# Up and down units of an MLP taken in turn, and six more up units by seven block products

### What does this kernel compute?

```python
x = x + g_a * (mixed @ w_out)
h2 = rms_norm(x, norm_mlp) * (1.0 + sc_m) + sh_m
x = x + g_m * (jnp.square(jax.nn.relu(h2 @ w_up)) @ w_down)
```

### Which lines change?

The order of the MLP's units becomes up i, down i-2, up i+1, down i-1, for i from 2 on. All up units from 3 on, 13 in place of 7, use the seven products. The four sums of such a unit's weights are made one unit sooner: in the slots of the seven-product unit before it (for the first, in up 2 and down 0), into four `tmp` tiles in place of two. Of its seven pieces, five are split in the unit before it, and the last two (S3, S4) in its own first slot. The raw tile is given back to the loads after the three pieces that are read from it.

```diff
-    for g in range(1, 8):
-        out += [("up", 2 * g), ("up", 2 * g + 1), ("dn", 2 * g - 2), ("dn", 2 * g - 1)]
+    for i in range(2, 16):
+        out += [("up", i), ("dn", i - 2)]
...
-SEVEN = [u for u, x in enumerate(UNITS) if x[0] == "up" and x[1] >= 3 and x[1] % 2]
+SEVEN = [u for u, x in enumerate(UNITS) if x[0] == "up" and x[1] >= 3]
...
-PIECES = ["11", "12", "S1", "S3", "S2", "22", "S4"]
+PIECES = ["11", "12", "22", "S2", "S1", "S3", "S4"]
+FROM_RAW = 3
+SUMS = ["S1", "S3", "S2", "S4"]
...
+def weight_work(x, at):
+
+    y = SPLITS[x.split + 1] if x.split + 1 < len(SPLITS) else None
+    if x.half is not None or y is None or UNITS[x.u] == ("up", 0):
+        return [], [], []
+    own, others, added = [], [], []
+    if x.u in SEVEN:
+        own = [5, 6] if at == 0 else []
+        others = {1: [0], 2: [1], 3: [2], 4: [3]}.get(at, [])
+        if SPLITS[x.split + 2] in SEVEN:
+            added = {2: [0], 3: [1], 4: [2], 5: [3]}.get(at, [])
+    elif y in SEVEN:
+        others = [at - 1] if 1 <= at <= 5 else []
+        if y == SEVEN[0]:
+            added = [2, 3] if at == 0 else []
+    else:
+        shift = 2 if x.kind == "dn" and SPLITS[x.split - 1] in SEVEN else 0
+        others = [at - shift] if 0 <= at - shift < 4 else []
+        if UNITS[x.u] == ("up", 2):
+            added = [at - 6] if at >= 6 else []
+    return own, others, added
...
-            if x.u in SEVEN:
-                yield ("seven", x, c)
...
+            own, others, added = weight_work(x, at_)
+            if own:
+                for q in own:
+                    yield ("lo", x.split, q)
+            if x.u in SEVEN:
+                yield ("seven", x, c)
+            for q in others:
+                if q == 0:
                     yield ("hi", x.split + 1)
-                yield ("lo", x.split + 1, at)
-                if at == CUTS[x.split + 1] - 1 and SPLITS[x.split + 1] in AFTER:
+                yield ("lo", x.split + 1, q)
+                done_ = FROM_RAW if SPLITS[x.split + 1] in SEVEN else 4
+                if q == done_ - 1 and SPLITS[x.split + 1] in AFTER:
                     yield ("load", AFTER[SPLITS[x.split + 1]])
+            for q in added:
+                yield ("sums", SEVEN[0] if x.u not in SEVEN else SPLITS[x.split + 2], q)
...
-            return tmp[2 if b == "S3" else 3]
+            return tmp[("S2", "S4", "S3", "S1").index(b)]
...
-                    sp.wait_ge(s_lo, cuts(SPLITS.index(BEFORE[u]) + 1))
+                    n = SPLITS.index(BEFORE[u])
+                    sp.wait_ge(s_lo, cuts(n, FROM_RAW) if BEFORE[u] in SEVEN else cuts(n + 1))
...
-                if SPLITS[n] in SEVEN:
-                    sums(n, q)
```

More of the change, by code:

```diff
@@ L114 @@
 HALVED = [(1, 5), (1, 7), (2, 7), (3, 3)]
-LAST_SEVEN = {u + 1: u for u in SEVEN if u + 1 < len(UNITS) and UNITS[u + 1][0] == "dn"}
 class Tile:
@@ L1229, in hi @@
                     if b[0] == "S":
-                        act.wait_ge(s_sum, 4 * SEVEN.index(u) + ["S1", "S3", "S2", "S4"].index(b) + 1)
+                        act.wait_ge(s_sum, 4 * SEVEN.index(u) + SUMS.index(b) + 1)
                     if u == SEVEN[0] and b in WX:
@@ L1623, in halve, with sums @@
                 done(dve.tensor_tensor(tR[:, c, 1, :], tF[:, c, 1, :], tR[:, c, 0, :].bitcast(F32), ALU.subtract), s_tlo)
-            def sums(n, q):
-                u = SPLITS[n]
+            def sums(u, q):
                 w = raw[SLOT[u]][:]
-                one, three = columns(summed("S1")), columns(summed("S3"))
                 if q == 0:
                     dve.wait_ge(s_raw[SLOT[u]], raw_loads(u))
[L1632 to L1637, removed]
+                to = columns(summed(SUMS[q]))
+                one, two, op = ((cut(w, "21"), cut(w, "22"), ALU.add), (cut(w, "11"), cut(w, "21"), ALU.subtract),
+                                (columns(summed("S1")), cut(w, "11"), ALU.subtract), (cut(w, "12"), columns(summed("S2")), ALU.subtract))[q]
+                done(dve.tensor_tensor(to, one, two, op), s_sum)
             def seven(x, c):
@@ L1941, in _ @@
                     merge(*x)
+                elif ev == "sums":
+                    sums(*x)
                 elif ev == "combine":
```

### What did one profiled run look like?

How to read it: one execution, slowest core, us unless ns; L and a number is a source line. 1 busy time by engine, 2 the same in 40 slices (tenths; PEclk the granted TensorE clock), 3 DMA queues, 4 the chain that set the end, 5 groups by cost and what they waited for, 6 DMA issues and landing times.

```text
span 1135.0 us, 21600 instructions
## 1 busy us (share of the span) xinstructions
PE 1091.1 (96%) x8641; PEld 1032.5 (91%) x8641; DVE 734.8 (65%) x1608; ACT 528.1 (47%) x925; POOL 41.5 (4%) x33
## 2 busy tenths in 40 slices
PE   5899999998999999999999999899999999999997
PEld 4798889976999999999899998899999999999997
DVE  6736654454377877678875644787576666667665
ACT  3534556556553454544354224553525353352534
POOL 2400000000000000000000010300000000000001
PEclk9899999998999999999999999799999999999998
DMA  9884333212331323221323282123222232322202
GB/s 312 277 303 149 125 100 109 79 39 74 121 94 57 96 77 115 75 81 38 114 78 96 84 296 75 38 75 112 74 76 75 76 111 76 112 75 75 77 36 84
DMA packets 108776, 120.20 MB, mean 106 GB/s; under 512 B 2692, under 2 KB 98780, under 8 KB 108389
## 3 DMA queue, kind: packets, MB, share of 16 engines
q1 hardware_dynamic: 108677, 118.83, 32.3%
HBM read 108.99 MB, written 11.80 MB: 106 GB/s over the span
## 4 chain that ended last, share of the span: by engine, by line
PE 79%; DVE 11%; ACT 4%; issue 3%; SPq 2%; DMA 1%; DVEq 0%; ACTq 0%
PE PS L988 52%; PE PS L898 7%; PE PS L937 4%; PE PS L1097 3%; DVE wR L1610 2%; PE PS L957 1%; DMA ada<-in_w_ada 1%; ACT wR L1236 1%; DVE xhat L1572 1%; PE PS L928 1%; PE PS L1067 1%; SPq L719 1%; PE PS L1045 1%; PE PS L1031 1%; ACT pr L1406 1%
## 5 line engine op out<-in xcount | busy, mean ns | idle before, releaser
L988 PE MATMUL PS<-hR,wR 128*128 128x288 f32 x3072 | 435.7, 299 | 0.8 <-issue 0.8
L988 PEld LDWEIGHTS PS<-hR,wR 128*128 128x128 f32 x3072 | 415.0, 189 | 9.8 <-issue 8.9
L988 PE MATMUL PS<-actR,wR 128*128 128x288 f32 (+2 forms) x1920 | 258.2, 295 | 1.8 <-DVE actR L1804 1.8
L988 PEld LDWEIGHTS PS<-actR,wR 128*128 128x128 f32 x1920 | 255.3, 188 | 2.1 <-DVE actR L1804 2.0
L1610 DVE TENSOR_TENSOR wR<-raw,wR 128x512 fp32r<-128x512 f32 x232 | 163.9, 706 | 118.8 <-ACT wR L1236 112.2
L1236 ACT ACTIVATE wR<-raw 128x512 fp32r<-128x512 f32 x232 | 146.7, 632 | 65.5 <-PE PS L988 56.5
L937 PE MATMUL PS<-wR,hR 128*128 128x256 f32 x600 | 77.5, 286 | 0.0
L1677 DVE SCALAR_TENSOR_TENSOR xT<-PS,mods,xT 128x288 f32<-128x288 f32 x68 | 35.2, 518 | 64.4 <-PE PS L988 57.8
L937 PEld LDWEIGHTS PS<-wR,hR 128*128 128x128 f32 x600 | 73.4, 191 | 1.8 <-issue 1.7
L1382 ACT ACTIVATE tmp<-PS 128x576 f32<-128x576 f32 x32 | 20.9, 652 | 61.0 <-PE PS L988 49.5
L1097 PE MATMUL PS<-qe,ke 128*128 128x64 f32 x320 | 40.4, 269 | 1.4 <-DVE att L1860 1.3
(11 more groups left out here) (255 smaller groups left out, 1377.5 us busy)
## 6 DMA issues: line engine op xcount, KB each, us to landing
raw<-in_w_in SPq DMA_DIRECT2D x30, 1024.0 KB, 5.2
raw<-in_w_up SPq DMA_DIRECT2D x16, 1024.0 KB, 5.5
raw<-in_w_down SPq DMA_DIRECT2D x16, 1024.0 KB, 5.0
mid<-in_w_ada SPq DMA_DIRECT2D x12, 1024.0 KB, 5.0
ada<-in_w_ada SPq DMA_DIRECT2D x8, 1024.0 KB, 12.5
S<-in_state_hgrn SPq DMA_DIRECT2D x8, 512.0 KB, 4.6
out_hgrn_sample<-S SPq DMA_DIRECT2D x8, 512.0 KB, 6.6
raw<-in_w_out SPq DMA_DIRECT2D x4, 1024.0 KB, 5.7
```

The lines of the kernel that those rows point to most:

```text
L988: mm = pe.matmul(PS[:, 2 * x.pair + h, 0:size], weights(x, w, k, col), rhs[r], start=(k == 0 and n == 0), stop=(k == last and n == 2))
```

### What were the times without the change?

| what | value |
|---|---|
| median of 3 runs (lowest to highest) | 1136.85 us (1135.32 to 1138.96) |
| the profiled execution: time, span | 1136.93 us, 1135.0 us |
| mean granted TensorE clock, share of full | 0.984 |
| TensorE matmul, weight load: busy, share of the span | 1091.1 us (96%), 1032.5 us (91%) |
| VectorE, ScalarE: busy, share of the span | 734.8 us (65%), 528.1 us (47%) |
| stretch 760 to 1100 us, VectorE, mean of one: sum of two weight blocks (L1632 to L1637) | 692 ns |
| the same: addition of two partial results (L1647, L1653) | 459, 454 ns |
| the same: low part of an activation tile (L1660, L1724) | 759 ns |
| the same: conversion of an activation tile (L1723) | 460 ns |
| the same: scaling of the samples' part of a residual tile (L1679) | 225 ns |

### What happened to the run time?

The kernel now needs 2.0% more time.

The changed kernel takes 1160.45 us (median of 4 runs, 1158.62 to 1163.07) against 1137.9 us before it (4 runs): ratio 1.0196, 95% interval 1.0172 to 1.022. It is about 22 us slower, where 9.4 us faster was forecast.

The account below looks back on a forecast made before the run. TensorE alone was taken to set the pace, so time goes with the number of matmuls. Six units saving 1.57 us each, with VectorE's extra work hidden, gave 1136.85 - 9.4 = 1127.4 us, range 1125.0 to 1131.0.

Parts of the forecast that it names:

- Six units save 1.57 us each, 9.4 us: In the MLP, six up units turn from plain (12.72 us, 96 matmuls) to seven-product (11.15 us, 84): 9.4 us less.
- VectorE gets some 32 us more work, and is busy 80% of a pair of units: Six units cost VectorE 5.3 us more each; tightest seven-product up and down pair: 19.0 of 23.9 us, off the path.
- Each piece is ready well ahead of its product, so no wait reaches TensorE, or one of a few tenths: In the up and down units, split weight pieces precede their matmuls, down pieces by some 3 us; TensorE waits tenths at most.
- ScalarE no longer waits for sums in the middle of a unit: In seven-product up units, ScalarE was to have no mid-unit wait for weight sums; no size given.
- The way named for a slower kernel: VectorE falls behind in every pair, TensorE waits 2.4 us in six: 5 us slower, 1142 us; chance of over 0.3% slower 0.03.
- The row from 860 to 880 us: Profile stretch read as one plain and one seven-product unit: TensorE busy 20.00 of 20.00 us, VectorE 12.78 us.
- The two late pieces: S3 and S4, split at the unit's head, done about 2.8 us in, wanted at 6.3 and 7.9 us.
- The raw tile of the next up unit: Weight tile claimed to land about a slot before the unit in which its sums are made.

### Why was the prediction wrong?

The main cause, stated outright: in each down unit that follows a seven-product up unit, the change puts the first split of the next up unit on VectorE ahead of the residual of the down unit's first tile. That split needs a rounding that ScalarE makes only after seven operations on the activations of the up unit before. The residual (the addition of the finished tile to `xT`), ready by then, comes 3 us late (6.70 us into the down unit, against 3.74 with the splits one slot later), and with it the accumulator bank that TensorE's third tile wants. TensorE waits 1.73 us there and 0.59 us at the next tile in 11 down units, and 2.57 us once in the first of the 12: 28.3 us with what else is laid to such residuals. With that one split of 0.69 us moved one slot later, and everything else of the change kept, the waits on residuals are 1.2 us and the kernel takes 1130.85 us in place of 1160.45; with all five splits a slot later 1128.16 us.

- "Six units save 1.57 us each, 9.4 us." Right as a term. From the end of up unit 2 to the first transposition of the output (72 matmuls into the last two down units) the kernel before needed 342.06 us; the changed kernel with the five splits a slot later needs 333.50 us for the same stretch of the program, 8.6 us less, and the whole kernel is faster by the ratio 0.9909 (0.9883 to 0.9935).
- "VectorE gets some 32 us more work, and is busy 80% of a pair of units." Right: 31.6 us more, and 18.95 of 23.88 us in a pair. That it fits is shown too: in that pair TensorE did not wait at all.
- "Each piece is ready well ahead of its product, so no wait reaches TensorE, or one of a few tenths." This step failed: the waits are 28.3 us. The first half held: no wait on a weight piece appears in the trace. But the walk through the slots held the pieces only against the products that read them. It did not follow what stands behind a split in VectorE's queue, the residual that frees a bank. Nor did it add up ScalarE at that place: ReLU, square and rounding of both tiles, from 918.16 to 922.65, while the down unit had begun at 917.43.
- "ScalarE no longer waits for sums in the middle of a unit." True, and it hid a cost: making the sums a unit sooner put one of them (0.69 us) ahead of the up unit's closing additions, at the head of the same chain. With that sum put behind the additions the waits fell from 28.3 to 20.2 us and the time to 1149.4 us.
- The way named for a slower kernel, in which VectorE at 80% falls behind and TensorE waits 2.4 us a pair (5 us slower in all), had the right size for a pair, the wrong number of pairs (six, where 12 down units stand between two seven-product units) and the wrong reason. It laid the waits to the load of VectorE and to its strict order with a ScalarE round trip together; only the order is real, as the kernel with the same work and the splits a slot later has 0.5 us of waits. With two sums of a pair thinned to 8 of 128 columns the waits stayed at 28.4 us and a pair at 26.27 us; with two ScalarE operations of a pair left out and VectorE's work untouched they fell by 16.6 us, to 11.7.
- Three readings on the way were off, and none of them cost time. The row from 860 to 880 us, given for a plain and a seven-product unit, holds most of a seven-product unit and of the down unit behind it; from 760 to 1090 us TensorE is busy 330.00 of 330.00 us before the change, so what was read from it stands. The two late pieces are done 3.2 us into their unit and not 2.8. The raw tile of the next up unit is asked for at 901.66 and, at the 5.4 us that such a load takes in the median, there at about 907.1: just behind the start of the unit (906.27) and not a slot ahead of it, but still 6 us before its first sum (913.19).

The sum that the traces give: 28.3 us of waits + 1.6 us of one stretch at the lower clock - 9.4 us of matmuls = 20.5 us; measured over the same stretch of the program 363.59 - 342.06 = 21.5 us. Most of the rest is that a pair is 26.27 - 23.88 = 2.39 us longer than without the waits, where the waits add up to 2.32 us: 0.8 us in 11 pairs.

The kernel before had an offset here: in the down unit after a seven-product unit its splits began two slots in (`at -= 2` in `walk()`), and its trace has no such wait. No run took the offset out of the old order; the run with all five splits a slot later puts the same offset into the new one. The change kept such a shift for plain successors only, and starts the splits in slot 1 where the next unit is a seven-product one, which is now nearly always.

The Trainium skill, in the page PSUM — Partial Sum Buffer, section Engine vs sequencer instructions, says that the queues of ScalarE and VectorE are strict FIFO. This trace agrees: VectorE stood idle for 2.26 us ahead of the split at 923.41, while the residual behind it was ready (half of the 48 matmuls from 917.43, which took 6.52 us, were its tile's); with the five splits a slot later the residual started 3.74 us into its down unit in place of 6.70.

### What carries over to other kernels?

When work is moved to another slot of an in-order engine, check two deadlines: that of the thing moved, and that of everything behind it in the queue, above all operations that hand a bank back to the engine that sets the pace. An operation that waits for another engine's long chain belongs behind the short ones that free something, however small it is. A busy share says whether the work fits, not whether it fits in this order: VectorE did the same 18.9 us of work in pairs of 26.27 us and of 23.88 us. A wait at the same tile in every repetition, with the engine waited for idle just before (2.26 us here), is a sign to look at the order first; here moving one operation of 0.69 us cured it.

### What did the runs show of the hardware that was not expected?

A wait of TensorE can cost more than its length, and whether it does differs between runs. Busy time by stretch of the changed kernel, around the longest of its waits in the MLP (2.6 us, ended at 793.22). The columns: stretch and length, busy time of PE, PEld, DVE, ACT and POOL, then the granted clock, the DMA share and GB/s.

```profile
790.00:793.00 3.00, 0.88 (x7) 0.64 (x5) 1.72 (x4) 2.87 (x5) 0.00 (x0) 1.00 0.00 0
...
795.00:796.00 1.00, 1.00 (x6) 1.00 (x6) 0.96 (x2) 0.04 (x1) 0.00 (x0) 0.50 0.00 0
...
798.00:800.00 2.00, 2.00 (x17) 2.00 (x16) 1.87 (x4) 0.00 (x0) 0.00 (x0) 1.00 1.03 351
```

TensorE's weight loads had stood still for 2.57 us ahead of 793.22; TensorE resumed at full clock, and then the granted clock fell from 1.00 (2.4 GHz) to 0.50 (1.2 GHz) for some 3 us, in which it was busy all the time. The 48 matmuls from 793.22 took 8.16 us, where the 48 from 917.43 took 6.52: 1.64 us more. None of the later waits of 1.73 us was followed by a lower clock (the stretches from 800 to 1090 us have a mean of 1.00), and with two sums of a pair thinned a wait of 2.08 us at the same place was not either.

The length of the wait does not decide it alone. Ahead of the MLP, in code that the change does not touch, TensorE stands still for 2.19 us in every one of these kernels. In the changed kernel, and then in the one with all five splits a slot later:

```profile
558.04 1.14 PE L1118 MATMUL PS<-qe,ke 128*128 128x128 f32 x8 [2.19 <-DVE att L1886]
...
560.00:561.00 1.00, 1.00 (x10) 0.20 (x8) 0.93 (x3) 0.00 (x0) 0.00 (x0) 0.50 0.00 0
```

```profile
558.48 1.13 PE L1119 MATMUL PS<-qe,ke 128*128 128x128 f32 x8 [2.19 <-DVE att L1887]
...
560.00:561.00 1.00, 1.00 (x14) 0.43 (x12) 0.97 (x2) 0.00 (x0) 0.00 (x0) 1.00 0.00 0
```

Of the seven profiles the clock fell to 0.50 behind this wait in four and stayed at 1.00 in three; behind a wait of 1.76 us near 654 us (1.99 us by the weight loads, as the 2.57 and 1.73 us above are counted) it fell in the same four and in none of the three. What made the difference is not shown. Each time the lower clock costs some 1.7 us (from 559 to 563.5 us its mean is 0.62). Profiles can so lie microseconds apart in code that they share: the first down unit began at 759.97 us in the changed kernel and at 757.05 us in the one with two thinned sums, which had neither fall.

The Trainium skill's page TensorE: Matmul & The Clock Gate, Part 1, says that TensorE's activity releases the throttle. The trace agrees in so far as the lower clock came behind a stand-still, and ended, by 798 us, while TensorE was busy.
